# Moving retention's value and gate products from attention units 0 and 1 to behind the convolution's input products, in a two-layer hybrid trunk on one core

**Profiler page.** The page is one execution under the profiler, slowest core; times in us unless marked ns, Lnnn a source line. Parts: engine busy times, 40 slices in busy tenths (PEclk is TensorE's granted clock), DMA queues, the critical chain, the costliest instruction groups (busy, mean ns, idle before and its releaser), DMA issues.

```text
span 1300.8 us, 15653 instructions
## 1 busy us (share of the span) xinstructions
PE 1277.9 (98%) x6043; PEld 1025.9 (79%) x6043; DVE 965.5 (74%) x1090; ACT 819.2 (63%) x1195; POOL 31.1 (2%) x21
## 2 busy tenths in 40 slices
PE   8999999999999999999999999999999999999996
PEld 7878578888788675788888888888888888888885
DVE  2476464455415854799899989899899989889896
ACT  2125254444311344688888888888888888878885
POOL 0000000000000000010000000000000000000300
PEclk9999999999999989899999999999999999999999
DMA  8207095552520342899999999999999999999981
GB/s 340 114 1 301 38 387 194 194 194 92 203 97 1 159 180 79 335 399 387 378 367 381 389 379 366 395 372 375 393 373 373 389 379 355 392 370 359 416 365 40
DMA packets 35648, 367.59 MB, mean 283 GB/s; under 512 B 4080, under 2 KB 4208, under 8 KB 8048
## 3 DMA queue, kind: packets, MB, share of 16 engines
q1 hardware_dynamic: 32832, 356.56, 69.5%
q0 software_dynamic: 1440, 5.24, 1.0%
q10 hardware_dynamic: 1296, 4.72, 0.9%
HBM read 360.73 MB, written 5.77 MB: 282 GB/s over the span
## 4 chain that ended last, share of the span: by engine, by line
PE 94%; DVE 2%; ACT 2%; issue 1%; DMA 1%; SPq 0%; ACTq 0%; DVEq 0%
PE ps L615 90%; PE ps L618 4%; DVE wlU L1735 1%; DMA ring<-mix_in 1%; ACT arena L1189 0%; DVE wlD L1742 0%; ACT L1181 0%; ACT L1236 0%; DVE xn L1977 0%; ACT whU L1281 0%; ACT xn L1127 0%; DVE hTl L1856 0%; DVE x L1706 0%; DVE arena L1674 0%; DVE arena L1673 0%
## 5 line engine op out<-in xcount | busy, mean ns | idle before, releaser
L1735 DVE TENSOR_TENSOR wlU<-ring,whU 128x2048 fp32r<-128x2048 f32 x198 | 453.4, 2290 | 64.4 <-ACT whU L1281 60.3
L1281 ACT ACTIVATE whU<-ring 128x1024 fp32r<-128x1024 f32 x396 | 417.6, 1060 | 60.9 <-PE ps L615 53.3
L615 PE MATMUL ps<-whU,hTh 128*128 128x512 f32 x880 | 352.9, 401 | 1.7 <-DVE wlU L1735 1.7
L615 PE MATMUL ps<-whU,hTl 128*128 128x512 f32 x880 | 345.0, 392 | 0.0
L615 PE MATMUL ps<-wlU,hTh 128*128 128x512 f32 x880 | 343.0, 390 | 0.0
L1742 DVE TENSOR_TENSOR wlD<-ring,whD 128x2048 fp32r<-128x2048 f32 x97 | 222.2, 2290 | 39.3 <-ACT whD L1293 39.1
L1293 ACT ACTIVATE whD<-ring 128x1024 fp32r<-128x1024 f32 x194 | 205.0, 1065 | 59.3 <-PE ps L615 52.8
L615 PEld LDWEIGHTS ps<-whU,hTl 128*128 128x128 f32 x880 | 165.1, 188 | 36.0
L615 PEld LDWEIGHTS ps<-whU,hTh 128*128 128x128 f32 x880 | 165.3, 188 | 33.9 <-DVE wlU L1735 2.5
L615 PEld LDWEIGHTS ps<-wlU,hTh 128*128 128x128 f32 x880 | 166.1, 189 | 32.3
L615 PE MATMUL ps<-whD,gTh 128*128 128x512 f32 x428 | 168.6, 394 | 0.4 <-DVE gTl L1760 0.4
(11 more groups left out here) (217 smaller groups left out, 943.8 us busy)
## 6 DMA issues: line engine op xcount, KB each, us to landing
ring<-moe_in SPq DMA_DIRECT2D x88, 2048.0 KB, 8.2
ring<-moe_in SPq DMA_DIRECT2D x88, 1024.0 KB, 8.4
ring<-ffn_in SPq DMA_DIRECT2D x11, 2048.0 KB, 8.0
ring<-mix_in SPq DMA_DIRECT2D x6, 3072.0 KB, 10.3
ring<-ffn_in SPq DMA_DIRECT2D x11, 1024.0 KB, 7.5
ring<-mix_in SPq DMA_DIRECT2D x4, 2048.0 KB, 13.2
ring<-mix_in SPq DMA_DIRECT2D x2, 2176.0 KB, 8.4
ring<-mix_in SPq DMA_DIRECT2D x2, 2112.0 KB, 13.9
```

What stands on the lines that cost most here:

```text
L615: return nc.tensor.matmul(o, lhsT, rhs, start=first, stop=last, skip_group_check=True)
L1281: A(whU[:, p, :], ring[:, f.slot(J), p * PIECE:(p + 1) * PIECE], ACT.Copy).then_inc(s_hi, 1)
L1735: V.tensor_tensor(wlU[:, w, :], raw, whU[:, w, :].bitcast(F32), ALU.subtract).then_inc(s_lo, 1)
```

**Timings so far.**

| | before |
|---|---|
| time, median of 3 runs | 1296.44 us (1295.47 to 1297.73) |
| profiled execution: its own time, and its span | 1302.82 us, 1300.8 us |
| TensorE matmuls busy | 1277.9 us, 98% of the span |
| VectorE busy | 965.5 us, 74% |
| ScalarE busy | 819.2 us, 63% |
| chain that ended last | PE 94%, DVE 2%, ACT 2%, issue 1%, DMA 1% |

**Task.**

```python
def token_mixer(h, w_in, cmp_pe, cmp_w1, cmp_w2, conv_w, conv_b, conv_ln_g, conv_ln_b, conv_pw, ret_gn, w_out):
    proj = h @ w_in
    offs = np.cumsum(IN_SPLITS)[:-1].tolist()
    (q, k_c, v_c, k_s, v_s, k_w, v_w, gl, conv_in, rq, rk, rv, rg) = jnp.split(proj, offs, axis=-1)
    o_a = nsa_mixer(q, k_c, v_c, k_s, v_s, k_w, v_w, gl, cmp_pe, cmp_w1, cmp_w2)
    o_b = conformer_conv(conv_in, conv_w, conv_b, conv_ln_g, conv_ln_b, conv_pw)
    o_c = retention(rq, rk, rv, rg, ret_gn)
    return jnp.concatenate([o_a, o_b, o_c], axis=-1) @ w_out

def conformer_conv(u, conv_w, conv_b, ln_g, ln_b, conv_pw):
    a, gt = jnp.split(u, 2, axis=-1)
    h = a * jax.nn.sigmoid(gt)
    h = lax.conv_general_dilated(h, conv_w[:, None, :].astype(h.dtype), window_strides=(1,),
                                 padding=[(CONV_K - 1, 0)], dimension_numbers=('NWC', 'WIO', 'NWC'),
                                 feature_group_count=CONV_CH) + conv_b
...
def retention(q, k, v, gate, gn_g):
...
    intra = jnp.einsum('nbhqk,nbhkd->nbhqd', intra, vc)
...
    return (jax.nn.silu(gate.astype(jnp.float32)) * o).astype(gate.dtype)
```

**Change tried.** The two stages `rvg` leave BESIDE of units 0 and 1 and enter HEAD: the first directly behind the convolution's two input products `cg` and `ca`, the second behind the convolution's first part. On TensorE, which has no part in `conv`, both follow `ca` and precede the queries' first product `q` 0. The products, their weights and their readers are the same, and it applies to both layers.

```diff
 HEAD = [("stat", 0), ("nT", 0), ("stat", 1), ("vsw", 0), ("nT", 1), ("rqk", 0), ("vsw", 1), ("rqk", 1),
-        ("cg", 0), ("ca", 0)] + conv(0, 1) + [("q", 0), ("retT", 0)] + conv(1, 4) + [("q", 1), ("retT", 1)] + conv(4, 7) + \
+        ("cg", 0), ("ca", 0), ("rvg", 0)] + conv(0, 1) + [("rvg", 1)] + [("q", 0), ("retT", 0)] + conv(1, 4) + [("q", 1), ("retT", 1)] + conv(4, 7) + \
        [("ks", 0)] + conv(7, 9) + [("kcv", 0), ("score", 0), ("score", 1), ("kcv", 1)] + conv(9, 12)
 
 AHEAD = {6: [("convB", 0), ("hidT", 0), ("hidT", 1), ("rsilu", 0)], 8: [("retcat", 0)]}
 
-BESIDE = {0: [("rvg", 0)] + conv(12, 14), 1: [("rvg", 1)] + conv(14, 16), 2: [("rets", 0), ("rets", 1)],
+BESIDE = {0: conv(12, 14), 1: conv(14, 16), 2: [("rets", 0), ("rets", 1)],
```

**Predicted.** TensorE was taken to bound the head, with TensorE and VectorE level in units 0 and 1. 13.74 - 2.62 = 11.1 us per layer, 22.2 for two, gave 1318.7 us; a little for the clock made 1320, range 1312 to 1330.

**Effect.** The edit cost 2.4% of the run time.

| | before | after |
|---|---|---|
| time, median | 1297.09 us (4 runs) | 1328.87 us (1326.29 to 1330.89, 4 runs) |
| after / before | | 1.0236, 95% interval 1.0211 to 1.0261 |
| profiled execution: its own time, and its span | 1302.82 us, 1300.8 us | 1330.89 us, 1328.5 us |
| TensorE busy | 1277.9 us | 1287.1 us |
| VectorE busy | 965.5 us | 964.5 us |

A forecast was written before the change was run, and what follows sets the result against it.

The forecast's parts named there:

- The cost in the head: In the head, TensorE has no idle time to hide the products, so its end moves back 13.74 us per layer.
- VectorE carries units 0 and 1 when the products leave: In units 0 and 1, VectorE's 19 us of blocks, taps and maxima still stand before unit 4's scores, in the same order.
- What comes back: Behind the blocks, taps and maxima, only VectorE's idle time waiting for TensorE returns: 0.53 + 0.36 + 1.73 = 2.62 us.
- The half clock: TensorE standing still in units 0 to 2 may lower its clock: about 5 us per layer where it happens; little added.
- The other side: Head's VectorE idle time takes the taps, units shrink 13.74 us, layer 1's low clock stays away: about 1291 us; faster, chance 0.04.

**Why the prediction was right in direction and low in size.**

The main cause: the two products of retention's values and gates were moved out of attention units 0 and 1, where TensorE did them while VectorE was busy with the convolution's taps, into the projections ahead (the head), where TensorE had no idle time. There they cost their full 13.74 us per layer. The units they left hardly shrank, because VectorE's own line there was as long: the blocks for the compressed keys, which need the head's last product, then the taps and the score maxima. From the blocks' start to unit 4's first product of the compressed keys the kernel took 29.11 us with the products and 27.9 us without them: 1.2 us came back of 13.74.

The prediction forecast 1320 us, in a range of 1312 to 1330; the measured 1328.9 us lie near the top of it. Direction and main mechanism came as forecast; two terms were mis-sized, and both errors made the forecast too low.

- **The cost in the head, 13.74 us per layer: right.** The prediction let the head end later by the products' whole length. In the trace after, the products take 48.63 to 62.37 us of layer 0, with TensorE busy ahead of them and behind them, and everything behind the head starts that much later.
- **VectorE carries units 0 and 1 when the products leave: right, and shown from both sides.** With the products cut to an eighth in their old place, 24 us of TensorE work vanished and the kernel took 1298.2 us, against 1297.4 before; in layer 1, which kept full clock late in the units, 1.2 of 12 us came back. With the products in the head and all taps moved into VectorE's idle time there, the time fell by 19.0 us, to 1309.9. With five of the sixteen tap parts moved so in the kernel before, three of them out of the units (5.5 us), nothing changed (1297.6 us), since there TensorE is as long.
- **What comes back, 2.62 us per layer: the term was mis-sized; it measured 1.2 us.** The prediction counted three times in which VectorE idled for TensorE (0.53, 0.36 and 1.73 us) as time that a TensorE running ahead would give back. The first two went. The third didn't (1.90 us after): VectorE waits there for retention's product, which itself needs VectorE's multiplication by the decay. In before TensorE was busy all that time, which hid this; in after it waits 1.35 us for the multiplication. That idle time is a round trip, and no work taken off TensorE ahead of it shortens it. With this term the order of the work alone costs 2 x (13.74 - 1.2) = 25 us.
- **The half clock, about 1.3 us in the sum: the other mis-sized term, too small, and it cost time at another place.** The prediction expected it behind TensorE's standstill in units 0 to 2. It priced it well, about 5 us where it happens, but added only a little. Behind the 8 us stand the clock did fall (0.69 from 105 to 112 us), but in the profiled execution this cost nothing, as the chain of waits runs through VectorE there. What cost time came in unit 8, behind TensorE's wait of 1.9 us for the normalized retention: in layer 0, where the kernel before had full clock, the next 53 matmuls took 12.26 us instead of 7.33. Layer 1 had half clock there in both profiled executions. Measured, the change cost 31.8 us; the order accounts for 25, and the 7 us that remain are put down to half clock. That share is argued and not shown: with the wait in unit 8 filled by matmuls of zeros in both kernels, the difference was still 29.4 us. In the trace of the filled kernel after, the clock fell a second time in layer 0's units, now where TensorE sets the pace, for 3.1 us. Filling the stand in unit 1 too only moved the fall of the clock to such a place (1329.2 us). How the 7 us divide between the two places, and in which executions, stays open.
- **The other side, VectorE taking up the taps in the head's idle time: didn't happen, for the reason given.** The order of stages is fixed on each engine; VectorE idled 22.88 us in the head with taps left to do, because they stood behind the keys' copy in its list. Moved ahead by hand they did fill that time, but the kernel still ended at 1309.9 us, above before. The step from the blocks to unit 4 then took 18.2 to 19.8 us, a gain of 9.3 to 10.9 us against the 13.74 paid, and layer 0 had the half clock in unit 8 as well (12.25 us for the 53 matmuls).

**What to carry to other kernels.**

Work that fills an engine beside another engine's equally long line is free where it stands, and costs its full length wherever its own engine is already the limit; before moving it, read the busy time of both engines in the stretch it leaves, not only whether the place it goes to is tidy. Where two engines run level, taking work off one of them alone wins nothing (24 us of TensorE work removed: no gain; 5.5 us of VectorE work per layer taken out of the units: no gain). And before counting an engine's idle time as time to be won back, ask whether the result it waits for is itself made from something this engine does just before. The trace of the kernel before need not show it: here TensorE was still busy and waited for VectorE only once its other work was gone.

**What the runs showed of the hardware.**

TensorE's granted clock fell behind waits much shorter than the 8 us stand, and not each time. The 1.9 us wait for the normalized retention left the stretch behind it at about half clock (0.50 and 0.52, so 1.2 GHz against 2.4) in both layers of after, in one layer of before and in one layer of the kernel with all taps ahead, and at full clock in the other layer of these two and in both layers of the two other kernels that left it unfilled: 4 times of 10. Filled with 17 matmuls of zeros it ran at full clock in all 6 layers. A product of 8 pieces of 64 columns took 1.00 us at full clock (at 87.22 us of before) and 1.94 at half (at 104.99 us of after). Late in layer 0's units it fell too with the products cut to an eighth and in both versions of the kernel after with waits filled, behind waits of 1.2 to 1.75 us, and not in the trace of after, whose wait there was 1.35 us. The Trainium skill, "TensorE: Matmul & The Clock Gate", Part 1, says that the gate knows two levels and that the lower one is the default, which activity lifts. The traces agree in the two levels and in what the 17 matmuls of zeros did; 70 of them in the stand of unit 1 held full clock for some 8 us behind it.
